# A decoder step on eight cores: cache gathers moved to V's projection, value pages into the weight ring, Q's units later between V's tiles

### Which function is being tuned?

```python
h = rms_norm(x, g_pre_mix)
proj = h @ w_in                                   # [glu | q | k | v | gate_conv | gate_att]
u = glu[..., :CONV_CH] * jax.nn.sigmoid(glu[..., CONV_CH:])
conv_d, new_buf = conv_branch(u, conv_buf, ...)   # causal depthwise conv (31), LayerNorm, swish, C->D
k_all = jnp.concatenate([past_k, k], axis=1)      # past_k = cache_k[page_table], 1024 positions
v_all = jnp.concatenate([past_v, v], axis=1)      # past_v = cache_v[page_table]
att_d = stick_breaking(q, k_all, v_all, att_bias) @ w_att_out
merged = sigmoid(gate_conv) * conv_d + sigmoid(gate_att) * att_d
x = x + rms_norm(merged @ w_o, g_post_mix)
hf = rms_norm(x, g_pre_ffn) @ w_ffn_in
x = x + rms_norm((silu(hf[..., :D_FF]) * hf[..., D_FF:]) @ w_ffn_out, g_post_ffn)
```

### What was edited?

The order of steps has Q's two units one and two V tiles later (`V 0,2` and `V 0,3` ahead of the first, `V 1,0` between them), and the transposes of q stand behind `V 1,2` and no longer behind `V 1,0`. GpSimd starts the key gathers once K's projection is done, the value gathers once glu is done, and clears `qbd` after them. The value pages lie in slots 8 and 9 of the ring; these two hold their first weights (units 27 and 28) once the cached values were multiplied (`PV`). Units 14 to 28 are spread anew over the slots. The late loads (`g_o` and what follows it) are issued behind unit 26 in place of unit 28.

```diff
--- before.py
+++ after.py
@@ -83,7 +83,8 @@
 WARM_UP = 11
 
 
-SLOT = list(range(8)) + [0, 1, 2, 3, 4, 5, 8, 9, 0, 1, 6, 10, 11, 7]
+SLOT = list(range(8)) + [0, 1, 2, 3, 4, 5, 6, 10, 0, 1, 7, 11, 2, 3, 4, 5, 6, 10, 0, 8, 9, 1]
+VALUE_SLOTS = (8, 9)
 ROUNDED = {SPLIT + u % SPL: u for u in range(SPLIT - SPL, SPLIT)}
 for u in range(len(SLOT), len(UNITS)):
     SLOT.append(SLOT[u - RAW])
@@ -120,8 +121,8 @@
     st += [("W", 3), ("U", 2), ("W", 4), ("U", 3), ("VS", 0), ("W", 5), ("BE",), ("U", 4), ("VS", 1), ("W", 6), ("KN",), ("U", 5)]
     st += [("UE",), ("W", 7), ("V", 0, 0), ("UT",)]
     st += [("CV", n) for n in range(2 * KC)]
-    st += [("V", 0, 1), ("NP", U_Q), ("NS", U_Q), ("VSE",), ("V", 0, 2), ("NP", U_Q + 1), ("NS", U_Q + 1), ("QE",), ("V", 0, 3), ("V", 1, 0), ("QT",)]
-    st += [("V", 1, t) for t in range(1, 4)] + [("VE",)]
+    st += [("V", 0, 1), ("V", 0, 2), ("VSE",), ("V", 0, 3), ("NP", U_Q), ("NS", U_Q), ("V", 1, 0), ("NP", U_Q + 1), ("NS", U_Q + 1), ("QE",)]
+    st += [("V", 1, 1), ("V", 1, 2), ("QT",), ("V", 1, 3), ("VE",)]
     after = {
         10: [("CS",), ("PS", 0)],
         11: [("PS", 1), ("SC",), ("SZ",)],
@@ -377,6 +378,7 @@
         w_raw = at("w_raw", [P, RAW, KU, UC], F32, w_place)
         w_lo = at("w_lo", [P, SPLIT, KU, UC], F32R, w_place)
         w_hi = at("w_hi", [P, SPL, KU, UC], F32R, w_place + 4 * SPLIT * KU * UC)
+        v_pages = at("v_pages", [P, PAGES, C], F32, w_place + 4 * VALUE_SLOTS[0] * KU * UC)
         hq = at("hq", [P, KD, ROW], F32, take(4 * KD * ROW))
         cT = at("cT", [P, KC, ROW], F32, take(4 * KC * ROW))
         tT = at("tT", [P, KC, ROW], F32, take(4 * KC * ROW))
@@ -415,7 +417,6 @@
         left_s = at("left_s", [P, LS + 1], F32, R + 1056)
         wgt_s = at("wgt_s", [P, GP + 1, P], F32, R + 2112)
         own_s = at("own_s", [P, C], F32, R + 3648)
-        v_pages = at("v_pages", [P, PAGES, C], F32, R + 5696)
         aT = at("aT", [P, KF, ROW], F32, R + 5696)
         mT = at("mT", [P, KD, ROW], F32, R + 22080)
         hfT = at("hfT", [P, KD, ROW], F32, R + 25152)
@@ -485,6 +486,8 @@
                     sp.wait_ge(s.own_ready, 1)
                 if PREVIOUS[u] is not None:
                     sp.wait_ge(*USED[PREVIOUS[u]])
+                elif SLOT[u] in VALUE_SLOTS:
+                    sp.wait_ge(*s_filled(("PV", 0)))
                 elif u >= SPLIT:
                     sp.wait_ge(*USED[ROUNDED[SLOT[u]]])
                 sp.dma_start(w_raw[:, SLOT[u]], w_units[u - 2]).then_inc(s.raw_loaded[SLOT[u]], 16)
@@ -528,7 +531,7 @@
                     sp.wait_ge(*t_emptied(("UT",)))
                     sp.wait_ge(s.ld_state, 16)
                     sp.dma_start(u_out.rearrange("(k p) t -> p k t", p=P), uT[:]).then_inc(s.stored, 16)
-                elif u == 28:
+                elif u == 26:
 
                     sp.wait_ge(s.stored, 64)
                     sp.wait_ge(s.po_done, PAIRS)
@@ -1273,13 +1276,14 @@
                                                in_offset=bass.IndirectOffsetOnAxis(ap=idx[:, j:j + 1], axis=0))
 
             pool.wait_ge(s.idx_ready, 1)
+            pool.wait_ge(s.kt_done, 2 * PAIRS)
+            for j in range(PAGES):
+                load_page(keys[:, j].rearrange("p k c -> p (k c)"), cache_k, j).then_inc(s.key_loaded[j], 16)
+            pool.wait_ge(*acc_filled("glu_a"))
+            for i, j in enumerate(VALUE_PAGES):
+                load_page(v_pages[:, i], cache_v, j).then_inc(s.value_loaded[i], 16)
             pool.wait_ge(*t_filled(("UT",)))
             pool.memset(qbd[:], 0.0).then_inc(s.zeroed, 1)
-            for j in range(PAGES):
-                load_page(keys[:, j].rearrange("p k c -> p (k c)"), cache_k, j).then_inc(s.key_loaded[j], 16)
-            pool.wait_ge(s.v_done, 4)
-            for i, j in enumerate(VALUE_PAGES):
-                load_page(v_pages[:, i], cache_v, j).then_inc(s.value_loaded[i], 16)
 
 
 def kernel(**inputs):
```

### What did one profiled run look like?

The page is one execution under the profiler, slowest core; times in us unless marked ns, Lnnn a source line. Parts: engine busy times, 40 slices in busy tenths (PEclk is TensorE's granted clock), DMA queues, the critical chain, the costliest instruction groups (busy, mean ns, idle before and its releaser), DMA issues.

```text
span 240.4 us, 5417 instructions; the slowest of 8 cores (230.7 to 240.4 us)
## 1 busy us (share of the span) xinstructions
PE 229.7 (96%) x2421; PEld 129.3 (54%) x2421; DVE 86.9 (36%) x116; ACT 73.1 (30%) x149; POOL 21.5 (9%) x26
## 2 busy tenths in 40 slices
PE   7699999999899959999999999999999999999993
PEld 6699986776687327445344343444434445534431
DVE  0579678989980046280103123100110101100003
ACT  2777598320042004851020123411110102220011
POOL 1000000058700730000000000000000000000000
PEclk9799999999999967999999999999999999999999
DMA  6999998999999999999996999999999999998001
GB/s 135 288 319 326 346 337 278 304 324 238 313 311 347 344 332 320 337 350 320 323 312 208 352 319 327 342 326 327 342 350 335 348 342 339 345 328 331 1 3 65
DMA packets 14654, 71.15 MB, mean 296 GB/s; under 512 B 3684, under 2 KB 4708, under 8 KB 7336
## 3 DMA queue, kind: packets, MB, share of 16 engines
q1 hardware_dynamic: 13208, 66.54, 83.7%
q0 software_dynamic: 1280, 4.20, 5.3%
q10 hardware_dynamic: 144, 0.08, 0.2%
HBM read 69.87 MB, written 0.93 MB: 294 GB/s over the span
## 4 chain that ended last, share of the span: by engine, by line
PE 94%; DMA 3%; issue 1%; ACT 1%; DVE 0%
PE ps L589 38%; PE ps L612 19%; PE ps L553 10%; PE ps L694 9%; PE ps L667 5%; PE ps L564 4%; DMA xw<-x_w 3%; PE ps L784 2%; PE ps L807 2%; PE ps L795 1%; PE ps L682 1%; PE ps L619 1%; PE ps L830 1%; PE ps L840 0%; PE ps L834 0%
## 5 line engine op out<-in xcount | busy, mean ns | idle before, releaser
L589 PE MATMUL ps<-w_raw,hfT 128*32 128x512 f32 (+1 forms) x384 | 42.0, 559 | 0.0
L1258 DVE SCALAR_TENSOR_TENSOR hid<-ps,small,silu_f 64x256 f32<-64x256 f32 (+2 forms) x12 | 6.7, 589 | 48.7 <-PE ps L612 29.5
L612 PE MATMUL ps<-w_raw,hfT 128*32 128x256 f32 (+1 forms) x384 | 22.5, 361 | 0.0
L589 PE MATMUL ps<-w_raw,aT 128*32 128x512 f32 x176 | 20.6, 593 | 0.0
L589 PEld LDWEIGHTS ps<-w_raw,hfT 128*32 128x32 f32 x384 | 11.7, 110 | 15.9 <-issue 12.1
L589 PE MATMUL ps<-w_raw,hq 128*32 128x512 f32 (+1 forms) x192 | 20.1, 530 | 0.0
L612 PEld LDWEIGHTS ps<-w_raw,hfT 128*32 128x32 f32 x384 | 12.2, 110 | 14.5 <-issue 10.2
L1048 ACT ACTIVATE silu_f<-ps,small 64x256 f32<-64x256 f32 (+2 forms) x12 | 6.6, 548 | 31.4 <-PE ps L589 27.8
L1068 DVE TENSOR_TENSOR w_lo<-w_raw,w_hi 128x2048 fp32r<-128x2048 f32 x6 | 13.6, 2278 | 2.3 <-ACT w_hi L858 2.3
L612 PE MATMUL ps<-w_raw,hq 128*32 128x256 f32 (+1 forms) x192 | 12.3, 344 | 1.5 <-issue 1.5
L553 PE MATMUL ps<-hH,w_hi 128*128 128x258 f32 x64 | 11.0, 298 | 2.7 <-ACT w_hi L906 2.7
(11 more groups left out here) (166 smaller groups left out, 318.0 us busy)
## 6 DMA issues: line engine op xcount, KB each, us to landing
w_raw<-w_units SPq DMA_DIRECT2D x57, 1024.0 KB, 16.3
xw<-x_w SPq DMA_DIRECT2D x8, 516.0 KB, 10.5
g_o<-g_post SPq DMA_DIRECT2D x1, 384.0 KB, 9.3
xo<-x_own SPq DMA_DIRECT2D x1, 384.0 KB, 9.9
g_y<-g_post SPq DMA_DIRECT2D x1, 384.0 KB, 13.3
u_out<-uT SPq DMA_DIRECT2D x1, 256.0 KB
y_out<-yy SPq DMA_DIRECT2D x1, 256.0 KB
consts<-consts SPq DMA_DIRECT2D x1, 218.0 KB, 13.6
```

Of the source, the lines that this page charges most:

```text
L589: last = pe.matmul(ps[TILE * j:TILE * j + TILE, b, 0:n], rows_[:, k, TILE * (j % 2):TILE * (j % 2) + TILE], w, start=(first and i == 0), s ...
L612: last = pe.matmul(out, rows_[:, k, TQ:ROW], w, start=(first and i == 0 and b != b_p), stop=(done and i == len(ks) - 1), skip_group_check= ...
L1258: dve.scalar_tensor_tensor(out=hid[TQ:P, i % 2, cols], in0=bank[TQ:P, 0:cols.stop - cols.start], scalar=r_2[TQ:P, n:n + 1], in1=silu_f[TQ: ...
```

### What were the times without the change?

| what | value |
|---|---|
| time, median of 3 runs | 242.17 us (241.9 to 242.5) |
| the profiled execution's own time | 242.52 us |
| span of its slowest core (3) | 240.4 us |
| spans of the 8 cores | 230.7 to 240.4 us |
| PE busy | 229.7 us (96%) |
| DVE, ACT, POOL busy | 86.9, 73.1, 21.5 us |
| chain that ended last, by engine | PE 94%, DMA 3%, issue 1%, ACT 1% |
| DMA | 71.15 MB, mean 296 GB/s |

### What was expected?

TensorE was taken to bound the kernel, with 94% of the chain of waits. Core 3 could save up to 4.9 us, but core 1, 2.5 us below and gaining about half, limits it: 242.2 - 3 = 239.2 us, range 236.3 to 242.5.

### What happened to the run time?

New time over old: 0.974, so faster.

The changed kernel took 236.53 us (235.3 to 236.85, 4 runs) against 242.33 us of the kernel before on the same chip: ratio of times 0.974, 95% interval 0.970 to 0.978.

The account below looks back on a forecast made before the run.

Parts of the forecast that it names:

- the idle time near 82 to 89 us: Core 3, 82 to 89 us: TensorE idle 2.41 us beside the value gathers; moving them should remove those 2.4 us.
- an instruction stream that runs dry: TensorE, 82 to 89 us: matmuls 0.85 and 1.10 us late because value gathers share DMA engines with small matmuls.
- The slowest core after the change: Core 1, at 237.9 us, 2.5 us below core 3, becomes slowest; about half a microsecond comes off it too.
- The size of the saving on core 3: Core 3, 82 to 92 us: 2.4 us idle plus at most 2.5 us from half clock, up to 4.9 us.
- What the early gathers cost: Rival: key gathers near 34 us, beside V's small matmuls, bring 2.4 us stalls and half clock; about 244 us; slower 0.15.
- The loads held: Units 27 and 28 wait for the cached values' use near 118 us, wanted near 147 us; loads ought to hold.

### Why the kernel became 2.6% faster, and why the prediction saw half of that

**The main cause.** The kernel went from 242.33 to 236.53 us because TensorE no longer starves beside the value gathers. While GpSimd issues indirect gathers beside dense small matmuls, matmuls that have nothing to wait for come late on the four cores of one die, and on the two slowest, cores 1 and 3, the clock then fell to half. The value gathers stood just there, beside the gates and the key products. On core 3, the slowest, the stretch from the first gate matmul to the first matmul of the convolution's output took 44.63 us; with the gathers moved it takes 38.06 us, the figure that cores 4 to 7 had all along. With the value gathers alone put back behind V, and the ring, Q's order and the early key gathers left as changed, the kernel took 241.69 us (0.995 of before) and the stretch was 41.7 to 44.1 us again on the four cores.

**That the idle time near 82 to 89 us comes with the value gathers: right.** The prediction took it for an instruction stream that runs dry as the gathers share the DMA engines. The first half of that reading fits: matmuls of a unit already begun, which wait for nothing, came one to five at a time. The second half, the sharing of the DMA engines, is refuted: with the value pages brought by plain loads of the same bytes at the same time the stretch was 38.1 to 38.2 us on all cores, be it from SyncE's queue (238.55 us) or from GpSimd's own (238.71 us). That these two times are not nearer to 236.5 us fits the chip on which they were run: there the longest span of the cores without the stall was 236.45 us in the median of the kernel before, which gives a time of about 238.5 us (an estimate). With gathers from eight fixed pages instead of the table's, the stall stayed (242.26 us, 0.999 of before). So the stall goes with the indirect form. The Trainium skill, "DMA: Bandwidth & Descriptors", section "SWDGE vs HWDGE vs iDMA", says that GpSimd's software builds the descriptors of its own DMAs, and that indirect ones are among them. The trace agrees on the second point: one queue, which the profile calls software_dynamic, moved 1280 packets when GpSimd gathered keys and values, and 1280 when it gathered keys and loaded values plainly. By the page, software descriptors alone could have been the cause; the run with GpSimd's plain loads says that they are not enough.

**The slowest core after the change: wrong, and this is the step that failed.** The prediction took 3 us off the time because core 1, 2.5 us below core 3, would become the slowest, and it credited core 1 with half a microsecond only, without a reason. Core 1 had the same stall: its stretch between the same two matmuls took 43.89 us before and 38.07 us after, 5.8 us less, and its span fell from 237.9 to 233.8 us. Cores 0 and 2 gave back 3.7 and 3.8 us. The span of core 1 was read, its timeline was not; a core with the same program on the same die had to be suspected of the same stall. This term alone held the forecast at 239.2 us: core 3 was credited with more than 3 us, so its own gain did not enter the sum. Taking each core's own excess over 38.06 us off its span gives 233.8 us for core 3 and 232.1 us for core 1. With the 2.1 us that the time lay above the longest span before (242.5 less 240.4 us) that is about 236 us; 236.53 us was measured.

**The size of the saving on core 3: too small as well.** The sum was 2.4 us of idle time plus at most 2.5 us for 5 us at half clock, at most 4.9 us in all. The same stretch gave back 6.57 us. Two things were missed. Matmuls that arrive one by one still count as busy while each runs, so idle time is a lower bound: core 0, at full clock from 80 to 96 us, had 1.39 us of idle time from 82 to 89 us and lost 3.7 us. And on core 3 the clock was halved for longer than the window that was read: its record is 0.5 from 86.5 to 93.3 us, 6.8 us. The distance from one matmul to another holds all of it.

**What the early gathers cost: seen as the rival, small in fact.** The fear was that stalls of 2.4 us, with a half clock after, would move to the early place, for a time of 244 us. Stalls do stand there, but they hardly grew: V and Q together, from V's first matmul to the first gate matmul, took 31.0 us on core 3 against 30.19 us before, and 28.9 us on a core that is free of them. Of the slowest core's gain of 6.57 us, 0.81 us is given back. The loads held: from the convolution's output to the last matmul seven cores took 115.3 us and one 115.4 us in the changed kernel (before, seven took 115.3 us and one 115.9 us), though two ring slots are lent to the values until 112.6 us on core 3.

**Q's later place: a term the prediction did not have.** With Q's order alone put back, V and Q took 33.6 and 36.3 us on cores 1 and 3 in the profiled execution, against 30.3 and 31.0 us with the full change (up to 32.3 us on a core in its repeat on another chip); the gate stretch was clean. GpSimd issued gathers over 31 us (35 to 66 us on core 3) and not over 14 us (51 to 66 us) as before, and Q's second unit, at 59.6 to 67.8 us, arrived in bits. With Q between the later V tiles, the unit that stood in the last of the gathers was the first one, and it lost less. So the later place spares TensorE some of the stall. What it is worth in the time is not shown: this kernel took 239.76 us (0.989 of before, 0.981 to 0.997), but two of its executions, at 238.5 and 238.6 us, are no longer than the about 238.5 us that the cores without the stall set on that chip, and the full change was not run there.

**The early key gathers.** With only the value gathers put back behind V, the key gathers ended by 53 us, ahead of Q, and V and Q took 28.9 us on cores 1 and 3, against 30.1 and 30.2 us in the kernel before. So the early start and Q's later place together free that stretch when the value gathers are not there; which of the two does it was not tried.

**Open.** What in the gather holds TensorE's instructions back, and why only one die shows it, cores 0 to 3 in the first profiles and on the chip of the run with the value gathers put back, cores 4 to 7 on another chip. That small matmuls suffer and wide ones do not is read from where the gaps stand in the traces; no run changed the matmuls alone. The Trainium skill, "Runtime: NRT & Kernel Launch", section "Instruction fetch mechanics", says that an engine's instructions are fetched in blocks of 16 KiB by a DMA queue of its own; by that, a late block could starve the engine. The instruction queue here moved 19 packets and 0.31 MB, some 16 KB each, in both kernels, which agrees with the block size, but the cores without a stall moved as many. Nor was a block under way while TensorE starved: in the trace of the kernel before, packets of that queue started at 80.7 and 97.4 us on core 1, whose gaps lie between 82.3 and 87.4 us, and at 82.9 and 99.7 us on core 3, with gaps from 84.2 to 88.0 us, and each took 0.90 to 0.92 us, as on cores without the stall. So these packets do not show a late block.

### What carries over to other kernels?

Place indirect gathers of GpSimd beside work that needs few instructions per microsecond (wide matmuls), and keep the dense small ones away from them: here the place of the value gathers was worth 5.8 and 6.6 us on the two slowest cores, of a time of 242 us. Price a stall by the distance between two matmuls that bracket it, compared with a core that is free of it, not by idle time; and look at every slow core before naming the next one to set the time. Where gathers are moved, look at what small matmuls stand in the new place: the order of work there belongs to the same change.

### What did the runs show of the hardware?

- Eight indirect gathers of 256 KB (128 rows of 2 KB) beside the gates, the scores and the key products (matmuls of 32 weight columns, the scores of 128) held TensorE back by 3.6 to 6.6 us on four cores of one die and by nothing on the other four. In the profile of the kernel before, and on the chip where the value gathers alone were put back, these were cores 0 to 3; on the chip of the run with pages 0 to 7 they were cores 4 to 7.
- The stall began some 6.5 us after the first gather was issued on core 3 (77.6 us, first gap at 84.2 us), and ended within 2 us of the last one's issue at 87.1 us. V's wide tiles, 24 matmuls in about 5.5 us, showed no gap beside the same gathers in the kernel after (core 3, 53.1 to 58.6 us).
- On cores 1 and 3 the granted clock was 0.5 (1.2 of 2.4 GHz) for 3.4 and 6.8 us, from amid such gaps on; on cores 0 and 2 it stayed at full. In the run with Q's order put back four wide matmuls took 1.95 us in place of 1.09 us.
- GpSimd issued eight plain loads of 256 KB in 4.32 us; eight gathers of the same size took it 9.5 us. Neither those plain loads nor eight that SyncE issued over 9.3 us left a gap in TensorE's work.
